# Output projection of a hybrid encoder step: the row and column splits moved into an earlier tile's wait, and a second half that starts with kept weight columns

## The chip, the core and the metric

The kernel runs on one core of a Trainium2 chip. The metric is the device time of one execution in microseconds (us), the median of several runs. Five engines work side by side and meet only at semaphores: PE (TensorE, matrix products into eight PSUM banks), DVE (VectorE), ACT (ScalarE), POOL (GpSimd) and SP (SyncE, which here issues the transfers).

## What is computed

One layer of a streaming encoder for 576 tokens (512 of a prompt, 64 of a sample) of width 1024. The output projection, `W_out` below, is what the change touches.

```python
proj = rmsnorm(x, norm1_w) @ w_in
o_r, new_shift, new_wkv = rwkv7_mixer(proj[..., :R_PROJ], ...)
o_m, new_conv, new_ssm = mamba2_mixer(proj[..., R_PROJ:], ...)
h = x + jnp.concatenate([o_r, o_m], axis=-1) @ w_out
h = h + peer_ffn(rmsnorm(h, norm2_w), ...)
y = rmsnorm(h, final_norm_w)
```

## The kernel before

**Four stages.** The input projection (to about 250 us), the two mixers (to 517 us), the second half of the output projection with the second norm (to 569 us), then routing and experts, which is products on PE almost without a gap (to the end).

**Three products for one.** A float32 product is made of three: an operand is split into a high part, which ACT copies, and a low part, the rest, which DVE or POOL subtracts. `three_products` (L121 to L125) issues high by high, low by high, high by low.

**The mixers** take the tokens in five tiles, 0 to 4; tile 4 holds 64 tokens and is the last. Each engine runs the same list of parts (`tile_parts`, L640): for tile i, B1, the levels L1 to L5 (L6 for full tiles), and B5; between the levels stand parts of the next tile (A) and of the one before (C). A level is a chain: PE makes `q`, DVE masks it into `level` (L1475), PE makes `x` from it, ACT takes that (L1265), and the next level begins. B5 solves for the new state; B1 of the next tile waits for that state (`b_fence`). PE's results go through the eight banks in the order of `mixer_jobs` (L668).

**The output projection, first half.** It is `om @ W_out`, with `om` (named `res_x`) of 1024 rows, worked on as eight row blocks (`dt`), and `W_out` as eight columns of 128 (`c`). The first 288 tokens, tiles 0, 1 and a part of 2, are projected inside tile 4's parts, in gaps. ACT splits the rows high at the end of B1 of tile 4 (L1317), DVE low in level 1 (`wout_o_lo`, L1582). A column's split (`out_split_high` L863, `out_split_low` L867) goes into one of four places, c % 4, that other tiles have given up. `out_piece(p)` (L869) multiplies half a column, rows 0 to 3 or 4 to 7, in 12 products; `out_add` (L882) adds it to x on DVE (L890). There are 16 pieces, wo0 to wo15; `out_pieces` (L661) says in which part each stands. SP loads the columns and x (`out_loads`, L950).

**Second half** (`project_out`, L1662), tokens 288 to 575, after the last tile. ACT and DVE split the rows (L1739, L1763); all eight columns are loaded again (L1690) and split by ACT (L1694) and by DVE (columns 0 and 1) or POOL (2 to 7; L1698). PE takes columns 0 to 7. Beside that the second norm runs: squares of half 0 (ACT, L334), their sum (DVE, L340), PE's column sum (`pe_sums`, L345 and L347), root (L351), inverse (L293), scaled rows `n_y` (L300), their high (L288) and low part (L307); then the same for half 1 as PE gives its columns (L1772). POOL also splits the first two weights of the stage that follows (L218).

Of the kernel before, what the change touches and what calls it, by code (L numbers as in the profile page):

```python
# [33 lines left out]
P = 128  # L34
# [284 lines left out]
class AddNorm(HalfNorm):  # L319


    def __init__(self, core, ctx, name, acts, which, bank):
        HalfNorm.__init__(self, core, ctx, name, acts, which, bank)
        self.added = core.norm_sems[2]

# [3 lines left out]
    def act_square(self, act, half, dt):  # L329
        if dt >= 3:  # L330
            act.wait_ge(self.added, half * (DT - 2) + dt - 2)
        elif half and dt:
            act.wait_ge(self.summed, self.b16 + 1)
        act.activation(self.slot(half, dt), self.x(half, dt), ACT.Square).then_inc(self.squared, 1)  # L334
# [326 lines left out]
def out_pieces(part, i):  # L661

    if i == NT - 1:
        return {"L2": (0, 1), "L3": (2, 3), "L4": (4, 5), "L5": (7, 8), "B5": (9,), "C1": tuple(range(10, 16))}.get(part, ())
    return (6,) if (part, i) == ("C4", NT - 2) else ()


def mixer_jobs():  # L668
# [4 lines left out]
    for part, i in tile_parts():  # L673
# [15 lines left out]
        if part == "B5":  # L689
            one[3:3] = pieces  # L690
# [48 lines left out]
def mix(core, params, rows_of_tile, om):  # L739
# [10 lines left out]
    with ExitStack() as ctx:  # L750
# [95 lines left out]
        LAST = NT - 1  # L846

# [90 lines left out]
        with nc.Block() as block:  # L938
            @block.sync
            def _(sp):  # L940
# [9 lines left out]
                def out_loads(sp):  # L950
# [29 lines left out]
            def _(pe):  # L980
# [105 lines left out]
                def b1(i, tok, T, rc, xc):  # L1086
# [11 lines left out]
                    if T == P:  # L1098
                        lo, hi = slice(0, HALF_T), slice(HALF_T, P)
                        o = [b.start(pe, f"al{e}", i) for e in range(2)]  # L1100
                        for q in range(4):
                            for e in range(2):
# [3 lines left out]
                                if q == 3:  # L1106
                                    b.finish(ins)

# [70 lines left out]
                def b5(i, tok, T, rc, xc):  # L1179
# [29 lines left out]
                    b.finish(ins)  # L1209
                    pe.wait_ge(om_rdy, i + 1)  # L1210
# [16 lines left out]
                    for p in out_pieces("B5", i):  # L1227
                        out_piece(pe, p)
# [6 lines left out]
                    b.finish(to_state(so, bh, us, False))  # L1235

# [21 lines left out]
            def _(act):  # L1258
# [46 lines left out]
                def b1(i, tok, T, rc, xc):  # L1305
# [49 lines left out]
                def b5(i, tok, T, rc, xc):  # L1355
# [5 lines left out]
                    take("om", i, om[:, 4:8, tok:tok + T], 4 * T)  # L1361
                    take("u", i, us[0:T], 512)
# [89 lines left out]
            def _(dve):  # L1452
# [91 lines left out]
                def b1(i, tok, T, rc, xc):  # L1544
                    b_fence(dve, i)

                    for e in range(2):
                        es = slice(e * HD, (e + 1) * HD)
                        TT(s0d[es, :, e, :], st[es, frm[i]], bc(dec2[es, i % 2, :, 0], 2, [HD, 4, HD]),
                           ALU.mult).then_inc(s0d_rdy, 1)  # L1550

                    for e in range(2):
                        in_blocks(f"m{e}", i, T, inv[0:T, e, 0], C_LEV)
                    for e in range(2):
# [6 lines left out]
                        TT(x, x, bc(cst[0:T, C_IDB:C_IDB + HALF_T], 1, [T, 12, HALF_T]), ALU.add).then_inc(first_rdy, 1)  # L1561

# [11 lines left out]
                def level(n):  # L1574
                    def run(i, tok, T, rc, xc):
                        for e in range(2):
                            in_blocks(f"q{n}{e}", i, T, pq[0:T, e], C_LEV + n * HALF_T)
                        if i == LAST and n == 1:
                            b.wait_taken(dve, "mz", LAST)
                            for dt in range(DT):  # L1580
                                dve.wait_ge(core.o_high, dt + 1)
                                dve.tensor_tensor(o_lo[:, dt], om[:, dt, 0:HALF], o_hi[:, dt].bitcast(F32),  # L1582
                                                  ALU.subtract).then_inc(core.o_low, 1)
                        if i == LAST:
                            for c in {1: (0,), 2: (1,), 3: (2,), 4: (3, 4), 5: (5, 6)}[n]:
# [33 lines left out]
                def b5(i, tok, T, rc, xc):  # L1619
                    if i == LAST:  # L1620
                        out_split_low(dve, 7)
                    for p in out_pieces("B5", i):
                        out_add(dve, p)
# [38 lines left out]
def project_out(core, acts, norm, following, u):  # L1662
# [3 lines left out]
    with ExitStack() as ctx:  # L1666
        KEPT = DT - 2
        more_h = core.sb("wout_wh", [P, KEPT, DT * P], F32R, ctx=ctx)
        more_l = core.sb("wout_wl", [P, KEPT, DT * P], F32R, ctx=ctx)
# [5 lines left out]
        def raw(c):  # L1675
            return u.raw[:, c % 4 // 2, c % 2]

        def wh(c):
            return u.hi[:, c] if c < 2 else more_h[:, c - 2]

        def wl(c):
            return u.lo[:, c] if c < 2 else more_l[:, c - 2]
# [17 lines left out]
        def sp_out(sp):  # L1700
            for c in range(4):
                load(sp, c)
            for n in range(4):
                sp.wait_ge(low, DT + 2 * n + 2)
                sp.dma_start(acts.x[:, 2 * n:2 * n + 2, cols], a["x"][:, 2 * n:2 * n + 2, cols]).then_inc(core.x_in[n], 16)
            for c in range(4, DT):
# [3 lines left out]
            sp.wait_ge(w_low, 2 * DT)  # L1710

        def pool_out(pool):
            pool.wait_ge(w_low, DT + 2)
            for c in range(2, DT):
# [5 lines left out]
        def pe_out(pe):  # L1720
            for c in range(DT):
                pe.wait_ge(w_low, DT + c + 1)
                if c >= 4:
                    pe.wait_ge(added, c - 3)
                for dt in range(DT):
                    if c == 0:
                        pe.wait_ge(low, DT + dt + 1)
                    w = slice(dt * P, (dt + 1) * P)
                    ins = three_products(pe, bank(c), wh(c)[:, w], wl(c)[:, w], acts.hi[:, dt, cols],
                                         acts.lo[:, dt, cols], dt == 0, dt == DT - 1)  # L1730
                ins.then_inc(done, 1)
                if c == 1:
                    norm.pe_sums(pe, 0)

        def act_out(act):
            for dt in range(DT):
                if dt == 6:
                    split_high(act, 0)
                act.activation(acts.hi[:, dt, cols], om[:, dt, cols], ACT.Copy).then_inc(high, 1)  # L1739
            split_high(act, 1)  # L1740
# [1054 lines left out]
```

## Time and profile before

| | us |
|---|---|
| median of 3 runs | 2471.6 |
| lowest, highest | 2470.35, 2476.43 |
| the profiled execution | 2467.47 |
| its span, first to last instruction | 2465.7 |
| PE busy | 2377.1 (96%) |
| DVE, ACT, POOL busy | 1575.9, 958.1, 615.3 |

The profiled execution is 4.1 us under the median; the instruction span lies 1.8 us inside it. A busy share over the whole span says little here, since 1896 us of it are the last stages. What the change can move lies between 428 and 570 us, and there the engines wait for one another.

### The profile page before, as it was taken

The numbers are of one execution on the slowest core, as the hardware profiler recorded it, in microseconds if no ns is written. First come the engines' busy times: TensorE is split into PE (matmuls) and PEld (weight loads), VectorE is DVE, ScalarE is ACT, GpSimd is POOL, SyncE is SP. The second block draws the span as 40 slices with busy tenths as digits, with TensorE's granted clock in tenths as the row PEclk, the third lists the DMA queues.
The fourth block names the chain that finished last, engine by engine and source line by source line (L and its number), as shares of the span: only waits on it lengthen the run. The fifth ranks groups of instructions, "written<-read, shape, count | busy, mean of one in ns | idle before, by whom it ended". The sixth has DMA issues, their size and how long they took to land.

```text
span 2465.7 us, 50425 instructions
## 1 busy us (share of the span) xinstructions
PE 2377.1 (96%) x20030; PEld 2326.6 (94%) x20030; DVE 1575.9 (64%) x2908; ACT 958.1 (39%) x1858; POOL 615.3 (25%) x302
## 2 busy tenths in 40 slices
PE   8997888889999999999999999999999999999998
PEld 7996777888999999999999999999999999999998
DVE  5545666567798959999454445444554455777776
ACT  4335554343333338999422222222222222222222
POOL 2434444233555551111311222112221120000000
PEclk9998999799999999999999999999999999999999
DMA  4441111242333334767623332323323323545451
GB/s 174 139 131 41 28 28 32 71 160 66 107 106 107 106 108 156 226 205 243 238 97 104 113 109 102 104 96 112 123 88 103 112 99 100 173 167 188 169 169 68
DMA packets 166351, 300.24 MB, mean 122 GB/s; under 512 B 12176, under 2 KB 103632, under 8 KB 162008
## 3 DMA queue, kind: packets, MB, share of 16 engines
q1 hardware_dynamic: 166232, 298.57, 36.4%
q8 instruction: 85, 1.39, 0.2%
q14 instruction: 34, 0.28, 0.0%
HBM read 234.23 MB, written 64.31 MB: 121 GB/s over the span
## 4 chain that ended last, share of the span: by engine, by line
PE 74%; DVE 2%; issue 1%; POOL 0%; ACT 0%; DMA 0%; SPq 0%; DVEq 0%; ACTq 0%; POOLq 0%
PE banks L123 23%; PE banks L125 23%; PE banks L124 23%; PE banks L2179 5%; PE banks L1882 1%; POOL u_low L2058 0%; DVE n_sq L340 0%; DVE n_y L300 0%; DVE gates_in L2568 0%; DMA u_raw<-arg_w_out 0%; DMA q_raw<-arg_w_q 0%; DVE res_lo L307 0%; DVE n_inv L293 0%; DVE gelu_out L2564 0%; DVE onehot_pairs L2267 0%
## 5 line engine op out<-in xcount | busy, mean ns | idle before, releaser
L123 PE MATMUL banks<-w_high,v_high 128*128 128x288 f32 x2048 | 604.0, 295 | 0.4
L125 PE MATMUL banks<-w_high,v_low 128*128 128x288 f32 x2048 | 604.3, 295 | 0.0
L124 PE MATMUL banks<-w_low,v_high 128*128 128x288 f32 x2048 | 602.9, 294 | 0.0
L123 PE MATMUL banks<-res_hi,u_high 128*128 128x288 f32 x1456 | 441.8, 303 | 10.0 <-DVE u_low L1698 7.1
L124 PE MATMUL banks<-res_lo,u_high 128*128 128x288 f32 x1456 | 429.9, 295 | 0.0
L125 PE MATMUL banks<-res_hi,u_low 128*128 128x288 f32 x1456 | 429.8, 295 | 0.0
L123 PEld LDWEIGHTS banks<-w_high,v_high 128*128 128x128 f32 x2048 | 384.1, 188 | 3.7 <-DVE w_low L2481 3.7
L125 PEld LDWEIGHTS banks<-w_high,v_low 128*128 128x128 f32 x2048 | 384.2, 188 | 0.0
L124 PEld LDWEIGHTS banks<-w_low,v_high 128*128 128x128 f32 x2048 | 384.1, 188 | 0.1
L2505 DVE TENSOR_TENSOR res_x<-banks,res_x 128x288 f32<-128x288 f32 x496 | 218.0, 454 | 250.3 <-PE banks L125 250.3
L2058 POOL TENSOR_TENSOR u_low<-u_raw,u_high 128x1024 fp32r<-128x1024 f32 x71 | 181.4, 2555 | 684.5 <-ACT u_high L2054 684.5
L2392 ACT ACTIVATE v_high<-v_raw 128x1024 fp32r<-128x1024 f32 x128 | 135.3, 1059 | 459.4 <-PE banks L125 459.4
L2476 DVE TENSOR_TENSOR gated<-gelu_out,gates_in 128x576 f32<-128x576 f32 x128 | 156.9, 1225 | 212.6 <-ACT gelu_out L2449 189.1
L123 PEld LDWEIGHTS banks<-res_hi,u_high 128*128 128x128 f32 x1456 | 274.7, 189 | 10.5 <-DVE u_low L1698 7.3
L124 PEld LDWEIGHTS banks<-res_lo,u_high 128*128 128x128 f32 x1456 | 274.7, 189 | 0.0
L125 PEld LDWEIGHTS banks<-res_hi,u_low 128*128 128x128 f32 x1456 | 274.0, 188 | 0.0
L123 PE MATMUL banks<-res_hi,q_wh 128*128 128x288 f32 x864 | 257.4, 298 | 0.4
L125 PE MATMUL banks<-res_hi,q_wl 128*128 128x288 f32 x864 | 254.9, 295 | 0.0
L124 PE MATMUL banks<-res_lo,q_wh 128*128 128x288 f32 x864 | 254.8, 295 | 0.0
L2481 DVE TENSOR_TENSOR w_low<-gated,w_high 128x576 fp32r<-128x576 f32 x128 | 189.0, 1477 | 54.6 <-ACT w_high L2441 54.6
L2267 DVE TENSOR_TENSOR onehot_pairs<-numbers,cur_keys 128x896 f32<-128x896 f32 x144 | 195.4, 1357 | 14.5 <-PE banks L2179 13.7
L2396 DVE TENSOR_TENSOR v_low<-v_raw,v_high 128x1024 fp32r<-128x1024 f32 x128 | 156.6, 1225 | 43.5 <-ACT v_high L2392 43.5
(391 smaller groups left out, 4213.8 us busy)
## 6 DMA issues: line engine op xcount, KB each, us to landing
v_raw<-arg_v SPq DMA_DIRECT2D x128, 512.0 KB, 3.8
scratch_gates<-gate_stage SPq DMA_DIRECT2D x18, 2048.0 KB, 7.8
gates_in<-scratch_gates SPq DMA_DIRECT2D x32, 1152.0 KB, 7.0
u_raw<-arg_u SPq DMA_DIRECT2D x35, 1024.0 KB, 5.6
q_raw<-arg_u SPq DMA_DIRECT2D x38, 512.0 KB, 3.6
scratch_hidden<-gelu_ahead SPq DMA_DIRECT2D x56, 288.0 KB, 2.3
gelu_out<-scratch_hidden SPq DMA_DIRECT2D x56, 288.0 KB, 2.9
in_raw<-arg_w_in SPq DMA_DIRECT2D x25, 512.0 KB, 4.6
```

What stands on the lines that cost most here:

```text
L123: pe.matmul(out, ah, bh, start=first, stop=False)
L124: pe.matmul(out, ah, bl, start=False, stop=False)
L125: return pe.matmul(out, al, bh, start=False, stop=last)
L1882: ins = pe.matmul(bank[0:T, (n % 4) * P:(n % 4 + 1) * P], qT[:, c % 2, tok:tok + T], keys[:, c % 2, :], start=True, stop=True)
L2058: pool.tensor_tensor(self.lo[:, jj % 2], self.raw[:, jj // 2, jj % 2], self.hi[:, jj % 2].bitcast(F32), ALU.subtract).then_inc(self.low, 1)
L2179: ins = pe.matmul(core.psum[:, g % BANKS, t * P:(t + 1) * P], pair[:, g % SLOTS, t, :], pair[:, g % SLOTS, FOUR + t, :], start=True, stop= ...
L2267: dve.tensor_tensor(pair[:, g % SLOTS, 0:n, :], bc(iota[:, :], 1, [P, n, N_KEYS]), bc(cur[:, g].rearrange("p a t -> p (a t)")[:, 0:n], 2, ...
L2392: act.activation(vh[:, q], v_raw[:, q], ACT.Copy).then_inc(v_high, 1)
L2396: dve.tensor_tensor(vl[:, q], v_raw[:, q], vh[:, q].bitcast(F32), ALU.subtract).then_inc(v_low, 1)
L2476: dve.tensor_tensor(prod[:, jj % 2, :], gelu[:, jj % 2, :], gates[:, par, :, jj], ALU.mult).then_inc(prod_done, 1)
L2481: dve.tensor_tensor(wl[:, par, jj, :], prod[:, jj % 2, :], wh[:, par, jj, :].bitcast(F32), ALU.subtract).then_inc(w_low, 1)
L2505: dve.tensor_tensor(x, core.psum[:, 4 + k % 4, 0:HALF], x, ALU.add).then_inc(out_added, 1)
```

## The change

Rows and column 0 of the first half are split in B5 of tile 3, where DVE waits for PE, no longer in B1 and L1 of tile 4. Pieces wo0 and wo1 stand at the end of B5 of tile 3 and of B1 of tile 4; L3 and L4 have one piece less, B5 of tile 4 one more and C1 one less. Column 1 is split in B1 (ACT) and L1 (DVE) of tile 4 where it was L2; columns 2 to 7 stay in their levels.

In the second half the columns 6 and 7 are not loaded and split again but used where the first half left them, and PE begins with them. Rows and columns go in the order 6, 7, 0 to 5. Columns 0 to 2 are loaded while the mixers still run, into a place that lies where `u.raw` will lie. All six remaining columns are split low by POOL. The first norm's column sum stands after PE's third column where it stood after the second.

```diff
 def out_pieces(part, i):
-    if i == NT - 1:
-        return {"L2": (0, 1), "L3": (2, 3), "L4": (4, 5), "L5": (7, 8), "B5": (9,), "C1": tuple(range(10, 16))}.get(part, ())
-    return (6,) if (part, i) == ("C4", NT - 2) else ()
+    return {NT - 2: {"B5": (0,), "C4": (6,)},
+            NT - 1: {"B1": (1,), "L2": (2, 3), "L3": (4,), "L4": (5,), "L5": (7, 8), "B5": (9, 10),
+                     "C1": (11, 12, 13, 14, 15)}}.get(i, {}).get(part, ())
...
+                    sp.wait_ge(core.wout_low, DT)
+                    job_done(sp, "wo9", LAST)
+                    for c in range(3):
+                        sp.dma_start(raw_ahead[:, c + 1], a["w_out"][c]).then_inc(core.wout_loaded[c], 16)
...
@@ ScalarE, B1, level and B5 @@
                     if i == LAST:
-                        a_over(act, LAST)
-                        b.wait_taken(act, "or", 2)
-                        b.wait_taken(act, "om", 2)
-                        for dt in range(DT):
-                            act.activation(o_hi[:, dt], om[:, dt, 0:HALF], ACT.Copy).then_inc(core.o_high, 1)
-                        out_split_high(act, 0)
+                        out_split_high(act, 1)
...
-                            for c in {2: (1,), 3: (2,), 4: (3, 4), 5: (5, 6)}.get(n, ()):
+                            for c in {3: (2,), 4: (3, 4), 5: (5, 6)}.get(n, ()):
...
                     take("om", i, om[:, 4:8, tok:tok + T], 4 * T)
+                    if i == LAST - 1:
+                        a_over(act, LAST)
+                        b.wait_taken(act, "or", 2)
+                        b.wait_taken(act, "om", 2)
+                        for dt in range(DT):
+                            act.activation(o_hi[:, dt], om[:, dt, 0:HALF], ACT.Copy).then_inc(core.o_high, 1)
+                        out_split_high(act, 0)
                     take("u", i, us[0:T], 512)
...
@@ VectorE, level and B5 @@
-                        if i == LAST and n == 1:
-                            b.wait_taken(dve, "mz", LAST)
-                            for dt in range(DT):
...
-                            for c in {1: (0,), 2: (1,), 3: (2,), 4: (3, 4), 5: (5, 6)}[n]:
+                            for c in {1: (1,), 3: (2,), 4: (3, 4), 5: (5, 6)}.get(n, ()):
                                 out_split_low(dve, c)
...
+                    if i == LAST - 1:
+                        b.wait_taken(dve, "mz", LAST)
+                        for dt in range(DT):
+                            dve.wait_ge(core.o_high, dt + 1)
+                            dve.tensor_tensor(o_lo[:, dt], om[:, dt, 0:HALF], o_hi[:, dt].bitcast(F32),
+                                              ALU.subtract).then_inc(core.o_low, 1)
+                        out_split_low(dve, 0)
...
@@ second half @@
+OUT_ORDER = (DT - 2, DT - 1, *range(DT - 2))
...
         def wh(c):
+            if c >= AGAIN:
+                return core.wout_kept[c - AGAIN][0]
             return u.hi[:, c] if c < 2 else more_h[:, c - 2]
...
         def pool_out(pool):
-            pool.wait_ge(w_low, DT + 2)
-            for c in range(2, DT):
+            for c in range(AGAIN):
                 split_low(pool, c)
...
-            for c in range(DT):
-                pe.wait_ge(w_low, DT + c + 1)
-                if c >= 4:
-                    pe.wait_ge(added, c - 3)
-                for dt in range(DT):
+            for k, c in enumerate(OUT_ORDER):
+                if c < AGAIN:
+                    pe.wait_ge(w_low, DT + c + 1)
+                if k >= 4:
+                    pe.wait_ge(added, k - 3)
+                for n, dt in enumerate(OUT_ORDER):
...
-                if c == 1:
+                if k == 2:
                     norm.pe_sums(pe, 0)
```

On DVE, from the end of B1 to level 1 of tile 4, this stood before (L1582 and L867 are the row splits and column 0's, L1638 begins C1 of tile 3):

```order
L1561 TENSOR_TENSOR mT_inv_blocks<-mT_inv_blocks,shape_constants 64x768
L1475 TENSOR_TENSOR level<-banks,shape_constants 64x256 x2
L1582 TENSOR_TENSOR wout_o_lo<-res_x,wout_o_hi 128x288 x8
L867 TENSOR_TENSOR wout_lo_a<-pm_in,wout_hi_a 128x1024
L1638 TENSOR_REDUCE small_b<-o_tok 128x8
L1639 TENSOR_SCALAR small_b<-small_b 128x8
```

And now, first B5 of tile 3 with the start of B1 (L1650 and L879 are the moved splits, L902 adds wo0), then the same stretch as above (L902 adds wo1, L879 splits column 1):

```order
L1566 TENSOR_TENSOR segments<-segments,cb_masked 64x4x64 x2
L1650 TENSOR_TENSOR wout_o_lo<-res_x,wout_o_hi 128x288 x8
L879 TENSOR_TENSOR wout_lo_a<-pm_in,wout_hi_a 128x1024
L1657 TENSOR_TENSOR state_tmp<-banks,s_mid_pairs 64x256 x2
L1660 TENSOR_TENSOR wkv_states<-state_tmp,decay_cols 128x256
L1573 TENSOR_TENSOR s_mid_pairs<-wkv_states,decay_cols 64x4x64 x2
L902 TENSOR_TENSOR res_x<-banks,res_x 128x288
```

```order
L1587 TENSOR_TENSOR mT_inv_blocks<-mT_inv_blocks,shape_constants 64x768
L902 TENSOR_TENSOR res_x<-banks,res_x 128x288
L1499 TENSOR_TENSOR level<-banks,shape_constants 64x256 x2
L879 TENSOR_TENSOR wout_lo_b<-dA_rows,wout_hi_b 128x1024
L1667 TENSOR_REDUCE small_b<-o_tok 128x8
```

Eight subtractions have left level 1 for the place ahead of `state_tmp`, and an addition has come into level 1.

On ACT, the second half up to the root of the first norm, before (L1739 rows, L1694 columns, L334 squares, L214 the next stage's weights):

```order
L1739 ACTIVATE res_hi<-res_x 128x288 x6
L1694 ACTIVATE u_high<-u_raw 128x1024 [waits wout_loaded0]
L1739 ACTIVATE res_hi<-res_x 128x288 x2
L1694 ACTIVATE u_high<-u_raw 128x1024 [waits wout_loaded1]
L1694 ACTIVATE wout_wh<-u_raw 128x1024 [waits wout_loaded2]
L334 ACTIVATE n_sq<-res_x 128x288 x3
L334 ACTIVATE n_sq<-res_x 128x288 [waits norm_added] x5
L1694 ACTIVATE wout_wh<-u_raw 128x1024 [waits wout_loaded3]
```

And now:

```order
L1773 ACTIVATE res_hi<-res_x 128x288 x8
L1730 ACTIVATE u_high<-wout_raw_ahead 128x1024 [waits wout_loaded0]
L1730 ACTIVATE u_high<-wout_raw_ahead 128x1024 [waits wout_loaded1]
L1730 ACTIVATE wout_wh<-wout_raw_ahead 128x1024 [waits wout_loaded2]
L335 ACTIVATE n_sq<-res_x 128x288 x3
L335 ACTIVATE n_sq<-res_x 128x288 [waits norm_added] x5
L1730 ACTIVATE wout_wh<-u_raw 128x1024 [waits wout_loaded3]
```

After the squares three columns are left to split where there were five, and no row split stands behind a column's load.

## Rows read from the trace of the kernel before

**Rows 1.** Busy time by stretch: stretch, length, then per engine busy us (instructions); granted clock, DMA.

```profile
428.80:446.30 17.50, 15.24 (x120) 14.63 (x117) 5.78 (x9) 2.77 (x5) 3.32 (x3) 0.70 0.01 1
446.30:461.00 14.70, 12.15 (x133) 11.43 (x133) 11.14 (x24) 7.23 (x16) 0.00 (x0) 0.54 0.26 75
472.20:494.10 21.90, 21.90 (x237) 20.31 (x236) 13.92 (x23) 8.63 (x15) 13.23 (x10) 1.00 0.30 97
494.10:517.20 23.10, 19.63 (x205) 18.44 (x204) 12.61 (x25) 3.54 (x7) 4.38 (x3) 1.00 0.07 23
569.50:2465.70 1896.20, 1881.88 (x14325) 1871.83 (x14325) 1241.57 (x2342) 705.90 (x1343) 405.33 (x158) 1.00 0.40 132
```

**Rows 2.** PE timeline, B1 of tile 4: start, us, operation, [idle before <- releaser].

```profile
446.30 1.09 PE L1092 MATMUL banks<-ident,a_r_hat 64*128 64x64 f32 x8 [1.57 <-DVE state_tmp L1628]
452.14 1.11 PE L1082 MATMUL banks<-mT_inv_blocks 64*64 64x64 f32 x8 [1.89 <-DVE mT_inv_blocks L1561]
```

**Rows 3.** PE in two half microseconds where its clock fell: busy us (instructions), granted clock, DMA.

```profile
442.50:443.00 0.50, 0.50 (x6) 0.79 0.00 0
466.50:467.00 0.50, 0.50 (x3) 0.69 0.09 33
```

**Rows 4.** PE timeline: products of wo1 and of wo2, the second and the last each.

```profile
466.64 0.40 PE L124 MATMUL banks<-wout_o_lo,wout_hi_a 128*128 128x288 f32 x1
469.00 0.44 PE L125 MATMUL banks<-wout_o_hi,wout_lo_a 128*128 128x288 f32 x1
472.40 0.29 PE L124 MATMUL banks<-wout_o_lo,wout_hi_b 128*128 128x288 f32 x1
473.72 0.29 PE L125 MATMUL banks<-wout_o_hi,wout_lo_b 128*128 128x288 f32 x1
```

**Rows 5.** DVE in level 1 of tile 4, and PE where level 2 waits.

```profile
455.35 3.02 DVE L1582 TENSOR_TENSOR wout_o_lo<-res_x,wout_o_hi 128x288 fp32r<-128x288 f32 x8
464.39 0.68 PE L1082 MATMUL banks<-level,mT_inv_blocks 64*64 64x64 f32 x8 [1.62 <-DVE level L1475]
```

**Rows 6.** Level 3 of tile 4: PE's q, DVE's split of column 2.

```profile
471.14 1.09 PE L1082 MATMUL banks<-mT_inv_blocks 64*64 64x64 f32 x16
472.80 1.21 DVE L867 TENSOR_TENSOR wout_hi_lo_c<-pm_in,wout_hi_lo_c 128x1024 fp32r<-128x1024 f32 x1
```

**Rows 7.** PE's gap in B5 of tile 4, and DVE's last adds.

```profile
498.43 0.46 PE L1241 MATMUL banks<-ident,y_mamba 64*128 64x64 f32 x4 [2.13 <-POOL y_mamba L1437]
514.30 2.67 DVE L890 TENSOR_TENSOR res_x<-banks,res_x 128x288 f32<-128x288 f32 x6
```

**Rows 8.** Start of the second half: ACT's row and column splits, PE.

```profile
517.27 2.11 ACT L1739 ACTIVATE res_hi<-res_x 128x288 fp32r<-128x288 f32 x6 [0.99 <-PEq L938]
530.22 3.88 ACT L1694 ACTIVATE wout_wh<-u_raw 128x1024 fp32r<-128x1024 f32 x4
523.00 0.61 PE L123 MATMUL banks<-res_hi,u_high 128*128 128x288 f32 x1 [7.14 <-DVE u_low L1698]
```

**Rows 9.** POOL and DVE in the second half.

```profile
524.90 2.36 POOL L1698 TENSOR_TENSOR wout_wl<-u_raw,wout_wh 128x1024 fp32r<-128x1024 f32 x1 [25.52 <-DVE u_low L1698]
531.34 12.05 POOL L1698 TENSOR_TENSOR wout_wl<-u_raw,wout_wh 128x1024 fp32r<-128x1024 f32 x5 [4.07 <-ACT wout_wh L1694]
543.35 4.96 POOL L218 TENSOR_TENSOR q_wl<-q_raw,q_wh 128x1024 fp32r<-128x1024 f32 x2
543.39 2.65 DVE L340 TENSOR_TENSOR n_sq<-n_sq 128x288 f32<-128x288 f32 x1
545.97 3.08 DVE L300 SCALAR_TENSOR_TENSOR n_y<-res_x,norms,n_inv 128x288 f32<-128x288 f32 x2
```

**Rows 10.** The chain that ended last, second half: start, us, what.

```profile
525.30 2.29 DVE n_sq L340
529.86 0.45 ACT n_sq L334
569.47 0.40 PE banks L123
```

More of the change, by code:

```diff
@@ L324, in __init__ @@
         self.added = core.norm_sems[2]
+        self.rows = [tuple(range(DT)), OUT_ORDER]
     def slot(self, half, dt):
@@ L333, in act_square @@
             act.wait_ge(self.summed, self.b16 + 1)
-        act.activation(self.slot(half, dt), self.x(half, dt), ACT.Square).then_inc(self.squared, 1)
+        act.activation(self.slot(half, dt), self.x(half, self.rows[half][dt]), ACT.Square).then_inc(self.squared, 1)
     def dve_add(self, dve, half, dt):
@@ L689, in mixer_jobs @@
         if part == "B5":
-            one[3:3] = pieces
+            if i == NT - 1:
+                one[3:3] = pieces[1:]
+                one[1:1] = pieces[:1]
+            else:
+                one += pieces
+        elif part == "B1":
+            one += pieces
         elif part[0] == "C":
@@ L846, in mix @@
         LAST = NT - 1
+        core.wout_kept = [(w_hi[n], w_lo[n]) for n in (2, 3)]
+        core.wout_raw_ahead = raw_ahead
         def job_done(eng, name, i):
@@ L1107, in b1 @@
                                     b.finish(ins)
+                    for p in out_pieces("B1", i):
+                        out_piece(pe, p)
                 def s1(i, tok, T, rc, xc):
@@ L1700, in sp_out @@
         def sp_out(sp):
-            for c in range(4):
-                load(sp, c)
+            load(sp, 3)
             for n in range(4):
+                pair = slice(OUT_ORDER[2 * n], OUT_ORDER[2 * n] + 2)
                 sp.wait_ge(low, DT + 2 * n + 2)
-                sp.dma_start(acts.x[:, 2 * n:2 * n + 2, cols], a["x"][:, 2 * n:2 * n + 2, cols]).then_inc(core.x_in[n], 16)
-            for c in range(4, DT):
+                sp.dma_start(acts.x[:, pair, cols], a["x"][:, pair, cols]).then_inc(core.x_in[OUT_ORDER[2 * n] // 2], 16)
+            for c in range(4, AGAIN):
                 load(sp, c)
@@ L1745, in act_out @@
                 split_high(act, c)
             following.split_high(act, 0)
-            for c in range(DT):
-                act.wait_ge(added, c + 1)
-                norm.act_square(act, 1, c)
-                if c == 1:
+            for k in range(DT):
+                act.wait_ge(added, k + 1)
+                norm.act_square(act, 1, k)
+                if k == 2:
                     norm.act_root(act, 0)
-                if c == 2:
                     following.split_high(act, 1)
-                if 3 <= c < 7:
-                    for dt in range(2 * c - 6, 2 * c - 4):
+                if 3 <= k < 7:
+                    for dt in range(2 * k - 6, 2 * k - 4):
@@ L1756, in act_out @@
                         norm.act_high(act, 0, dt)
         def dve_out(dve):
-            for dt in range(DT):
-                if dt == 6:
-                    split_low(dve, 0)
-                dve.wait_ge(high, DT + dt + 1)
+            for n, dt in enumerate(OUT_ORDER):
+                dve.wait_ge(high, DT + n + 1)
                 dve.tensor_tensor(acts.lo[:, dt, cols], om[:, dt, cols], acts.hi[:, dt, cols].bitcast(F32),
                                   ALU.subtract).then_inc(low, 1)
-            split_low(dve, 1)
@@ L1766, in dve_out @@
             for dt in range(1, DT - 1):
                 norm.dve_add(dve, 0, dt)
-            for c in range(DT):
+            for k, c in enumerate(OUT_ORDER):
                 x = acts.x[:, c, cols]
                 dve.wait_ge(core.x_in[c // 2], 48)
-                dve.wait_ge(done, c + 1)
-                dve.tensor_tensor(x, bank(c), x, ALU.add).then_inc(added, 1)
-                if c >= 2:
-                    norm.dve_add(dve, 1, c - 1)
-                if c == 2:
+                dve.wait_ge(done, k + 1)
+                dve.tensor_tensor(x, bank(k), x, ALU.add).then_inc(added, 1)
+                if k >= 2:
+                    norm.dve_add(dve, 1, k - 1)
+                if k == 2:
@@ L2681, in build @@
         x = core.sb("res_x", [P, DT, TOK])
+        with ExitStack() as place:
+            core.sb("below_raw", [P, 2, DT, TOK], ctx=place)
+            raw_ahead = core.sb("wout_raw_ahead", [P, 4, DT * P], ctx=place)
         with ExitStack() as both:
```

62 lines of the change are left out of this document (35 added, 27 removed).

## The prediction, made before the changed kernel ran

> **What bounds the kernel now.** I read the busy time by stretch first [rows 1]. From 569.5 us to the end PE is busy 1881.9 of 1896.2 us at the full clock: that stage neither gains nor loses by this change, it only begins earlier or later. All that counts is when PE's dense work starts, at 569.47 us in the chain of waits [rows 10]. Ahead of it lie a stretch at the low clock (446.3 to 461.0, granted clock 0.54 of full speed, that is nearly all at 1.2 GHz), one in which PE has no gap (472.2 to 494.1, busy 21.90 of 21.90, at 2.4 GHz) and the second half (from 517.2). Then I read the timelines of these three, engine by engine, for the last arrival at each wait.
>
> In tile 4 PE waits in level 2 for DVE's mask, 1.62 us at 464.39; DVE is late because it spends 3.02 us on the row splits and has C1 of tile 3 behind them [rows 5]. In levels 3 to 5 PE's own products are the bound. In the second half PE starts 5.7 us after ACT, at 523.00 against 517.27 [rows 8], but PE's start isn't what the end hangs on: the chain runs over the square sums on DVE, ACT's column splits, POOL's low splits, then DVE again [rows 9, 10].
>
> **The price of a piece.** Twelve products. In wo1 ten steps take 469.00 - 466.64 = 2.36 us, 0.236 each; in wo2 473.72 - 472.40 = 1.32, 0.132 each [rows 4]. So a piece costs 2.8 us at 1.2 GHz and 1.6 at 2.4 GHz.
>
> **Part by part, first half.** Plus is a gain.
>
> (a) *Moved splits and wo0, wo1.* The row splits and column 0's go to B5 of tile 3; from 428.8 to 446.3 DVE is busy 5.78 and ACT 2.77 of 17.5 us [rows 1], waiting for PE. ACT gets 8 x 0.35 + 1.0 = 3.8 us more [rows 8], DVE 3.0 + 1.2 [rows 5, 6], ahead of instructions that wait for PE anyway: price nothing. wo0 then fills the 1.57 us for which PE waits for the state [rows 2]. The clock has just fallen, at 442.8 [rows 3], so it costs 2.8 us and B1 starts up to 1.3 late; at the full clock, nothing. wo1 fills a wait of 1.89 [rows 2]: 0 to 1.0 late. DVE, the bound of this level, loses 3.0 us of row splits (column 1's split takes the place of column 0's), gets 0.45 for wo1's addition, and starts 0 to 1.3 later. Net 1.2 to 2.5 at PE's wait in level 2. PE with no gaps left may come to 2.4 GHz already in B1, low throughout before: then the transposes and block products ahead of DVE, 446.30 to 452.14 - 1.89 = 450.25 [rows 2], shorten by up to 1.9, and it is 4.4. I take +2.2, near the upper end of the two without a faster clock, since denser work makes a rise likelier. What is queued behind wo0 on PE is all of B1, and DVE and ACT wait for it; the bound above is theirs too.
>
> (b) *Level 2.* Before, the clock fell at 466.7, after that wait [rows 3], and wo1 ran low: 2.8 - 1.6 = 1.2 us lost. PE's wait now is shorter, or longer when the clock was up before. 0 to +1.2; I take half, +0.6.
>
> (c) *Level 3.* One piece less (1.6), but the one that stays, wo4, stands right behind q and needs column 2, which DVE splits in this same level. PE's q begins at 471.14 and is through at 472.16; the split runs 472.80 to 474.01 [rows 6]. A new wait of 1.85 us on PE, with x of level 3 and all later PE work behind it, and ACT and DVE waiting for x. So +1.6 - 1.85, about -0.2. If the gap makes the clock fall again, 1.2 is lost on a piece and some 0.4 on the level products around it, as after the 1.62 us wait; after a gap of 2.13 in B5 the clock stayed, 1.00 over that stretch [rows 1, 7]. One fall for two such gaps would make it -0.2 - 0.8 = -1.0; since PE is denser around this one I take -0.4, with ends -1.8 and -0.2.
>
> The Trainium skill's page "TensorE: Matmul & The Clock Gate", section "HAM oscillation — how this bites in real kernels", speaks against (c): waits between groups of products throttle the clock again, and each next group starts cold. By it (c) would be -1.8 and the total 7.25; the rows show one fall for two such gaps, and the sum goes by them.
>
> (d) *Level 4.* One piece less, nothing new late: PE dense. +1.6. The `or` transposes behind wo6 wait for POOL, which DVE starts earlier by the same amount (behind one addition less).
>
> (e) *B5 of tile 4.* wo9 goes into the wait of 2.13 before `om` [rows 7] and costs 1.6: hidden. Its cover is POOL's chain; without it 1.6 would be lost.
>
> (f) *C1.* DVE ends the stage with six additions, 2.67 us [rows 7]; now five: +0.45.
>
> First half: 2.2 + 0.6 - 0.4 + 1.6 + 0.45 = 4.45. Low end 1.2 + 0 - 1.8 + 1.6 + 0.45 = 1.45, high end 4.4 + 1.2 - 0.2 + 1.6 + 0.45 = 7.45.
>
> **Part by part, second half.** Times from ACT's first instruction (517.27 before). The early loads go out on SP behind wo9, ahead of the six pieces wo10 to wo15, so at least 72 x 0.132 = 9.5 us before the stage ends; before, a load with both its splits was through within the 5.7 us to PE's start [rows 8]. On SP only the stores of the states stand behind them. Price nothing. PE begins some 5 us earlier, and with its first additions waiting for DVE's square sums anyway, that alone gives nothing. What gives is POOL's and ACT's order. Before: POOL splits one column from 7.6 (524.90), waits, then five from 14.1 to 26.1, then two of the next stage to 31.0 [rows 9]. DVE's first square sum met POOL's first split and took 2.29 instead of 0.47 [rows 10]; the sum at 543.39 (2.65) and the `n_y` at 545.97 met the last two [rows 9]. So a DVE instruction with both operands in SBUF waits for the whole POOL instruction that runs, and DVE's final stretch begins when POOL ends: that end is the term.
>
> After: ACT's eight row copies end at 2.8, three columns (3.88 / 4 = 0.97 each [rows 8]) at 3.8, 4.75, 5.7; POOL splits them 3.8 to 11.1 (2.4 each). DVE's first sum may go at 6.5, meets the second split and waits to 8.6; the next meets the third, to about 11.2; from POOL's pause on the rest runs as before, where 527.26 to the last square at 529.86 took 2.6 with one sum more: last square at 13.2, done 13.65. ACT's fourth column is there at 14.6, POOL does three more (3 x 2.41) and the next stage's two (4.96): end at 26.85. Against 31.05: **+4.2**. The root of the first norm now stands behind one square more (0.4); POOL's end covers it. Bounds: if the sums weren't held up, POOL would go on without pause from 3.8 and end at 23.2: +7.8. One collision more, as the three splits begin 3.8 us earlier: 4.2 - 2.4 = +1.8.
>
> The page "SBUF — State Buffer" of the Trainium skill has it that DVE with two SBUF inputs and a POOL instruction that reads SBUF exclude each other, whoever starts first for its whole length; by it this term is 4.2, without it 7.8. The rows agree (2.29 and 2.65 where 0.47 is usual), and it goes against the gain, since three splits now lie under the square sums and not one.
>
> **Sum.** 4.45 + 4.2 = 8.65, ends 3.25 and 15.25. The profiled execution, 2467.47, would come to 2458.8; it lies 4.1 under the median, and I carry the gain over: 2471.6 - 8.65 = **2462.9**.
>
> **Rivals.** *POOL's early splits collide once more* than I count (second half +1.8): 2471.6 - 6.25 = 2465.4. For it: ACT's row copies, with DVE behind them, end at 2.8, POOL starts at 3.8. Chance 0.12. *The first half gives only its low end*, waits for wo0, wo1 and wo4 eating what goes: 1.45 + 4.2 = 5.65, 2466.0. For it: 1.2 GHz when wo0 and wo1 come, three new places where PE waits or others wait for it. Against: each fills a wait that exists. Chance 0.18. *The sums are not held up* (+7.8): 2471.6 - 12.25 = 2459.4. Against it stand the long rows [rows 9, 10]; 0.10. *Slower*: the new wait in level 3 throws the clock to 1.2 GHz and it stays there through the stretch that is pure PE work. Each us at the low clock loses half; 17.3 us of it use up the 8.65, and beyond that it is slower; were PE's 21.9 us of full-clock work [rows 1] all done low, 21.9 are lost: 2471.6 - 8.65 + 21.9 = 2484.9. For it: after 442.8 it stayed low into the stretch to 461.0 (0.54 of 14.7 us, so about 17 us in all). Against: there PE had gaps, here it has pieces. Chance 0.05. The forecast: 0.55.
>
> **How the numbers follow.** 0.3% of the time, 7.4 us, is about what a measurement of this kernel can tell from no change. The forecast's own spread (6.5 to 11.5) lies above that nine times in ten: 0.50, with the third rival and a little of the others 0.62 faster. Slower 0.05, the rest, 0.33, same. The range takes in the first three rivals and the 1.2 us between median and lowest run: 2457.5 to 2468.5.
>
> **What would show it.** In the changed profile: PE without idle time at the end of B5 of tile 3 and in B1; the wait in level 2 ending about 2 us earlier; a new PE wait of 1.5 to 2 us right before the first product with `wout_hi_lo_c`; the second half's first ACT instruction 4 to 5 us earlier; PE starting 1 us behind it; POOL's eight splits there ending 26 to 27.5 us behind it, and the dense stage 47.5 to 48.5 behind it where it was 52.2. It is wrong if DVE's sums show no long instructions, if POOL's end doesn't move, or if the last stage itself changes length.

## The result, and the profile after

| | before | after |
|---|---|---|
| median of 9 runs each | 2471.6 | 2458.95 |
| lowest, highest | 2468.65, 2477.14 | 2453.53, 2465.79 |
| ratio after / before, 95% interval | | 0.9941 [0.9926, 0.9955] |
| the profiled execution, its span | 2467.47, 2465.7 | 2458.95, 2457.2 |
| PE's dense work begins | 569.47 | 560.93 |

The change is faster, by 14.6 us by the ratio and 12.65 by the medians. Over all comparisons of this study, on several chips, the means are 2472.4 (100 runs of before; 12 more, `b_again` below, would make the gain 12.25) and 2460.4 (20 of after): 12.0 us, 95% interval 9.8 to 14.2. The forecast was 8.65. The two profiled executions differ by 8.5, as if every term had been right; that agreement was luck, as will be seen.

The changed kernel by stretch (stretch, length, busy us and instructions of PE, PEld, DVE, ACT, POOL; granted clock, DMA), to be held against [rows 1]:

```profile
441.60:445.40 3.80, 3.80 (x30) 3.51 (x29) 2.11 (x5) 0.60 (x1) 0.00 (x0) 0.58 0.36 124
445.40:459.05 13.65, 11.20 (x157) 10.13 (x157) 11.39 (x25) 3.33 (x7) 0.00 (x0) 1.00 0.12 40
467.21:482.90 15.69, 15.69 (x136) 14.72 (x137) 5.59 (x11) 5.00 (x9) 12.07 (x9) 0.67 0.32 101
560.90:2457.20 1896.30, 1881.92 (x14325) 1871.87 (x14325) 1241.59 (x2342) 706.12 (x1343) 405.19 (x158) 1.00 0.39 132
```

The last stage has not changed: 1896.3 us, busy 1881.9. B1 and level 1 of tile 4 now run at the full clock (1.00 where [rows 1] have 0.54), and levels 3 and 4, which had the full clock there, partly run at the low one (0.67).

PE's waits in the changed kernel (start, us, operation, [idle before <- releaser]), to be held against [rows 2, 5, 7]:

```profile
451.91 0.68 PE L1098 MATMUL banks<-mT_inv_blocks 64*64 64x64 f32 x8 [1.05 <-DVE mT_inv_blocks L1587]
459.05 0.68 PE L1098 MATMUL banks<-level,mT_inv_blocks 64*64 64x64 f32 x8 [0.74 <-DVE level L1499]
467.21 0.40 PE L123 MATMUL banks<-wout_o_hi,wout_hi_lo_c 128*128 128x288 f32 x1 [1.83 <-DVE wout_hi_lo_c L879]
494.37 0.46 PE L1263 MATMUL banks<-ident,y_mamba 64*128 64x64 f32 x4 [0.33 <-POOL y_mamba L1461]
```

The 1.57 before B1 is gone, 1.89 has become 1.05 at most, 1.62 in level 2 has become 0.74, 2.13 ahead of `om` has become 0.33. The new wait before wo4 is there with 1.83 us (1.85 forecast).

The second half in the timelines of the engines that [rows 8, 9] show; first ACT:

```profile
512.70 2.77 ACT L1773 ACTIVATE res_hi<-res_x 128x288 fp32r<-128x288 f32 x8 [1.57 <-PEq L950]
```

DVE there, its square sums, its first long scaling and the second inverse:

```profile
519.02 7.35 DVE L341 TENSOR_TENSOR n_sq<-n_sq 128x288 f32<-128x288 f32 x6 [2.80 <-ACT n_sq L335]
534.68 2.64 DVE L341 TENSOR_TENSOR n_sq<-n_sq 128x288 f32<-128x288 f32 x1
537.24 3.08 DVE L300 SCALAR_TENSOR_TENSOR n_y<-res_x,norms,n_inv 128x288 f32<-128x288 f32 x2
552.62 1.95 DVE L293 RECIPROCAL n_inv<-n_root 128x288 f32<-128x288 f32 x1 [2.91 <-ACT n_root L352]
```

POOL there, its last three column splits and the two of the next stage:

```profile
527.31 7.35 POOL L1734 TENSOR_TENSOR wout_wl<-u_raw,wout_wh 128x1024 fp32r<-128x1024 f32 x3 [3.51 <-ACT wout_wh L1730]
534.63 4.95 POOL L218 TENSOR_TENSOR q_wl<-q_raw,q_wh 128x1024 fp32r<-128x1024 f32 x2
```

POOL ends 26.88 us behind ACT's first instruction (26.85 forecast), PE's dense work begins 48.23 behind it (47.5 to 48.5 forecast).

### The profile page after: what moved, and what is told of

Same layout as the page of the kernel before. It is cut to its first block, busy times and chain, and to the rows that moved or that the text cites. A ratio compares the mean times of both kernels' runs of the same rounds, so it can differ in the third digit from the quotient of the medians.

```text
span 2457.2 us, 50418 instructions
## 1 busy us (share of the span) xinstructions
PE 2376.6 (97%) x20030; PEld 2324.5 (95%) x20030; DVE 1565.7 (64%) x2906; ACT 955.8 (39%) x1856; POOL 615.6 (25%) x302
## 4 chain that ended last, share of the span: by engine, by line
PE 75%; DVE 2%; issue 1%; ACT 1%; POOL 0%; DVEq 0%; ACTq 0%; POOLq 0%
PE banks L123 23%; PE banks L125 23%; PE banks L124 23%; PE banks L2209 5%; PE banks L1912 1%; DVE n_sq L341 0%; POOL u_low L2088 0%; DVE n_y L300 0%; DVE gates_in L2598 0%; DVE res_lo L307 0%; DVE n_inv L293 0%; DVE gelu_out L2594 0%; ACT wout_wh L1730 0%; DVE onehot_pairs L2297 0%; ACT res_hi L1773 0%
```

## Where the time varies: three traces of each kernel

I cut the path into four segments, at copies that ACT makes of PE's results and at DVE's second inverse: A from the copy of `u_sol`, the solution that B5 of tile 3 finds, to that of x2 in tile 4 (the `x` of level 2; this holds B1 and level 1), B to the copy of y in B5 of tile 4 (levels 3 to 5), C to ACT's first instruction of the second half (the rest of B5, and C1), D to the second inverse of that half. From there to the end nothing changes (1904.5 us, in some executions of both kinds of kernel 1906.1).

| us | A | B | C | D |
|---|---|---|---|---|
| before, three traces | 24.90, 24.72, 24.67 | 30.77, 29.27, 29.26 | 20.93, 26.14, 26.14 | 43.88, 44.47, 44.74 |
| after, three traces | 21.28, 21.33, 21.29 | 32.06, 27.49, 32.08 | 20.41, 20.35, 20.41 | 39.92, 39.92, 39.25 |
| gain, means | 3.5 | -0.8 | 4.0 | 4.7 |
| forecast, its terms | 2.2 (a) | 1.8 (b, c, d) | 0.45 (e, f) | 4.2 |

The means add up to 11.4, near the 12.0 of the runs. The first pair alone gives 3.6 - 1.3 + 0.5 + 4.0 = 6.8, and 1.7 us lie ahead of the segments (`u_sol` is copied at 440.67 before and at 438.95 after), where the clock was low for 7 us in the one trace and not in the other: together the 8.5 that looked like a confirmation. Ahead of the segments the change cost nothing: ACT makes 3.8 us of splits more there, and in each of the three traces `u_sol`'s copy still waits for PE (0.26 us at the least). But over the 17 traces of this study that copy lies anywhere from 436.8 to 448.4 us, a spread as wide as the whole gain, so the totals of two single traces say little; the segments leave this out. The big miss is C. Busy time by stretch (columns as above) for A, B and C in the third trace of before:

```profile
448.37:473.04 24.67, 18.50 (x196) 17.28 (x197) 16.90 (x37) 8.42 (x19) 0.00 (x0) 0.65 0.23 70
473.04:502.30 29.26, 29.22 (x336) 26.98 (x333) 18.00 (x31) 13.15 (x20) 15.22 (x11) 1.00 0.27 92
502.30:528.44 26.14, 23.47 (x180) 22.26 (x180) 10.87 (x22) 2.75 (x7) 2.83 (x3) 0.74 0.06 21
```

The same in the second trace of after:

```profile
445.17:466.50 21.33, 18.21 (x220) 16.81 (x221) 15.14 (x32) 4.53 (x10) 0.00 (x0) 0.92 0.26 88
466.50:493.99 27.49, 25.66 (x313) 23.84 (x310) 15.99 (x27) 13.17 (x20) 15.33 (x11) 1.00 0.23 78
493.99:514.34 20.35, 17.66 (x180) 16.51 (x180) 10.86 (x22) 2.75 (x6) 2.87 (x3) 1.00 0.29 104
```

In C the granted clock is 0.74 in the one and 1.00 in the other, for the same 180 PE instructions. The first trace of before has 1.00 there too, and from that one trace the prediction took the stretch as safe:

```profile
496.34:517.27 20.93, 17.43 (x180) 16.59 (x180) 10.86 (x22) 2.75 (x6) 2.96 (x3) 1.00 0.08 26
```

B is where the change lost time, in its first trace and its third, with the clock at 0.84 (the first):

```profile
460.23:492.29 32.06, 30.23 (x313) 28.02 (x310) 14.96 (x27) 13.04 (x20) 15.84 (x11) 0.84 0.21 67
```

Four more runs show this spread: each kernel twice again, unchanged.

> The kernel before once more, unchanged, for a second trace and for the granted clock of each of its runs. Theory 1 (the terms of the prediction are right and the trace that they were read from was a lucky one): the runs spread over some 8 us and follow the clock, about 2.5 us for each 0.001; the median lies near 2472, above the 2467.5 of the first trace. Then in this trace PE's dense work of the last stage begins 2 to 5 us later than 569.5, and the time lies in stretches at the low clock in the mixer. Theory 2 (a term of the sum is too small): this trace agrees with the first within 1 us, and the runs of before don't spread more than 0.1%.

Measured: ratio 1.0008 [0.9994, 1.0022], runs from 2470.05 to 2478.27; the end 3.0 us later than in the first trace by the span. Behind a wait of 1.99 us ahead of `om` the clock is low from 496.0 to 510.5. Theory 1 in its main point, but the slope is 1.6 us per 0.001 of granted clock over all runs of before, not 2.5.

> The changed kernel once more, unchanged. Theory 1 (terms right, spread by the clock): ratio 0.993 to 0.997 to before, dense work begins between 555 and 565 us, and where it differs from 560.9 the difference lies in stretches at the low clock between 0 and 515 us. Theory 2 (a term too small, same in every run): ratio 0.9935 to 0.995, dense work at 560.9 within 1 us.

Ratio 0.9948 [0.9928, 0.9968]; dense work at 562.6. This trace has the 1.83 us wait in level 3 and no fall behind it.

> The kernel before, unchanged, for a third trace: where the clock is low. If the fall in B1 comes with the waits there, it is low from about 442 to 460 as in the other two. If the fall behind the wait ahead of om is chance of the execution, it is there or not; where it is, C1 is longer by 2 to 5 us (26.1 from the copy of y to the second half in the second trace, 20.9 in the first).

A run of 2479.53. The clock was low from 450.5 to 468.0, in B1 as expected, and from 505.0 to 519.0, behind a wait of 2.00 us ahead of `om`.

> The changed kernel, unchanged, for a third trace: 20.3 us from the copy of y in tile 4 to the second half, at the full clock, as in both others; 21.3 from the copy of u_sol in tile 3 to that of x2; level 3 and 4 either at the full clock (17.5 us from x3 to y) or low for some 10 us (21.05).

A run of 2464.53. As expected; B was 32.08, the clock low from 474.5 to 485.0 behind the wait of level 3.

## Experiments

**The halves alone.** The first has the diff's parts in `out_pieces`, `mixer_jobs` and the mixer's engines, the second those in `project_out`, the norm's order and the early loads.

> The first half of the change alone (splits and pieces moved in the mixer); the second half of the output projection as in the kernel before, with all columns loaded and split again. Theory 1: -4.45 us against before (ratio 0.9982), first ACT instruction of the second half at about 512.7, dense work 52.2 behind it. Theory 2a (the term that is too small lies in the mixer, which loses less to the low clock in the average run): -9 to -10 us (0.996). Theory 2b (it lies in the second half): -4.5.

> The second half of the change alone: columns 6 and 7 kept, three columns loaded ahead, the order that begins with the kept ones; the mixer's pieces and splits as before. Theory 1: -4.2 us against before (0.9983), POOL's last split ends 26.9 us behind ACT's first instruction of the stage (31.0 before), dense work 48.2 behind it (52.2 before). Theory 2a: -4 to -5. Theory 2b (the missing gain lies here): -8 to -10 (0.9963), with the dense work 43 to 45 us behind.

First half: 0.9968 [0.995, 0.9986], that is 7.9 us; second half: 0.9981 [0.9963, 0.9998], 4.7 us. The second half is as forecast: POOL ends 26.81 behind ACT's first instruction, D is 39.86. So the missing gain is to be looked for in the mixer, theory 2a; these runs alone don't settle it, since the first half's interval, 3.5 to 12.4 us, takes in the 4.45 forecast too.

**Is it the wait ahead of `om`?** First the gap put back into the changed kernel:

```diff
-"B5": (9, 10), "C1": (11, 12, 13, 14, 15)
+"B5": (9,), "C1": (10, 11, 12, 13, 14, 15)
...
-                    if i == LAST:
-                        out_piece(pe, out_pieces("B5", i)[0])
                     pe.wait_ge(om_rdy, i + 1)
...
```

> The changed kernel with wo9 back behind u in B5 of tile 4 and wo10 back in C1, so that PE waits about 2 us ahead of om again. Theory C: in a part of the executions the clock falls there, and from the copy of y to the second half 24 to 26 us go by instead of 20.3; on average 2 to 4 us slower than the changed kernel, ratio to before 0.996 to 0.9975. Theory P: 0.45 us slower (one addition more at the end of C1), ratio as the changed kernel's, 0.994 to 0.995.

Ratio 0.9971 [0.9955, 0.9987]; its 12 runs lie 4.4 us (1.0 to 7.7) above the 20 of the changed kernel. PE's timeline at `om`:

```profile
492.74 0.69 PE L1260 MATMUL banks<-ident,y_mamba 64*128 64x64 f32 x4 [2.10 <-POOL y_mamba L1458]
```

Segment C of the same kernel, busy time by stretch:

```profile
490.68:516.00 25.32, 21.86 (x180) 20.70 (x180) 10.85 (x22) 2.75 (x7) 2.93 (x3) 0.80 0.23 83
```

25.32 instead of 20.4, clock 0.80, and the 1.0 to 7.7 leaves out the 0.45 of theory P: theory C. Then the gap filled in the kernel before, first with wo9 alone, which moves from behind u to ahead of `om`:

```diff
...
+                    for p in out_pieces("B5", i):
+                        out_piece(pe, p)
                     pe.wait_ge(om_rdy, i + 1)
...
-                    for p in out_pieces("B5", i):
-                        out_piece(pe, p)
                     b.wait_taken(pe, "u", i)
```

> The kernel before with one thing changed: wo9 stands ahead of om in B5 of tile 4, in PE's wait of 2.0 to 2.1 us, and no longer behind u. Theory C (that wait lets the clock fall in some executions, and the pieces of C1 then run at 1.2 GHz: low from 496.0 to 510.5 in the second trace of before, not at all in the first): full clock from B5's y of tile 4 to the end of C1 in this trace, 20.5 to 21.5 us from the copy of y to the second half's first ACT instruction (20.9 and 26.1 in the two traces of before), and 2 to 3.5 us gained over the mean of the runs, less about 0.6 for the wait for u's copy that wo9 covered: ratio 0.9988 to 0.9995. Theory P (the prediction's term e: the wait is covered, filling it gives nothing): ratio 1.000, and stretches at the low clock are as likely as before.

Ratio 0.9987 [0.9973, 1.0]. The gap only moved: 0.28 us ahead of `om`, but 0.68 at u's copy, and there the clock was low from 504.4 to 511.2. C is 22.20, not the 20.5 to 21.5 of theory C. PE's waits there, from its timeline:

```profile
499.66 0.46 PE L1241 MATMUL banks<-ident,y_mamba 64*128 64x64 f32 x4 [0.28 <-POOL y_mamba L1437]
504.29 1.79 PE L1191 MATMUL banks<-u_sol,rbT 64*64 64x64 f32 x15 [0.68 <-ACT u_sol L1265]
```

So both gaps filled, by wo9 and wo10, and nothing else changed in the kernel before:

```diff
-"B5": (9,), "C1": tuple(range(10, 16))
+"B5": (9, 10), "C1": tuple(range(11, 16))
...
+                    for p in out_pieces("B5", i)[:1]:
+                        out_piece(pe, p)
                     pe.wait_ge(om_rdy, i + 1)
...
```

> The kernel before with B5 of tile 4 as in the changed kernel and nothing else: wo9 in the wait ahead of om, wo10 behind u, C1 with five pieces. If the gaps on PE in B5 are what throws the clock down in C1: full clock there, 20.2 to 20.5 us from the copy of y to the second half (20.9 to 26.1 in four traces that have the wait, 22.2 with the gap at u), and 2.5 to 5 us faster than before on average, ratio 0.998 to 0.999. By the prediction's terms e and f: 0.45 us, ratio 0.9998.

Segment C of this kernel, busy time by stretch:

```profile
490.67:510.91 20.24, 17.65 (x180) 16.50 (x180) 11.56 (x23) 2.75 (x6) 2.84 (x2) 1.00 0.08 27
```

Ratio 0.9981 [0.9968, 0.9993], 4.7 us, and C at the full clock in 20.24. This one edit brings 4.7 us (1.7 to 7.9 by the interval) of the change's 12, where terms (e) and (f) had 0.45. Over all traces: with the wait of about 2 us ahead of `om` the clock fell in C in four of five (before's three, the second half alone, `om_gap`), with both waits filled in none of eleven.

**Do the pieces or the freed DVE bring the clock up in B1?** The changed kernel with the splits where the change has them, wo0 to wo5 where they were:

```diff
-NT - 2: {"B5": (0,), "C4": (6,)}, NT - 1: {"B1": (1,), "L2": (2, 3), "L3": (4,), "L4": (5,), ...
+NT - 2: {"C4": (6,)}, NT - 1: {"L2": (0, 1), "L3": (2, 3), "L4": (4, 5), ...
...
```

> The changed kernel with wo0 and wo1 back in level 2 and wo2 to wo5 in levels 3 and 4 (as in the kernel before), while the row splits and column 0's stay in B5 of tile 3: PE waits again at the end of B5 of tile 3 (1.6 us) and in B1 (1.9 us). Theory A (the two pieces in these waits are what brings the clock up in B1: low for 17.5 us in three traces of before, for 4 us in the three traces with the pieces there): the clock stays low through B1 and level 1, and from the copy of u_sol in tile 3 to that of x1 in tile 4 some 15.6 us go by instead of 14.85, to that of x2 about 24 to 25 instead of 21.3; on average 2 to 4 us slower than the changed kernel. Theory S (DVE's freedom from the row splits gives the gain by itself, the prediction's main term): x2 is at 21.3 to 22.5, and the kernel is at most 1.5 us slower.

Segment A of this kernel, busy time by stretch:

```profile
438.79:462.02 23.23, 18.47 (x196) 17.36 (x197) 14.59 (x30) 4.82 (x10) 0.00 (x0) 0.63 0.24 81
```

Ratio 0.9962 [0.9947, 0.9977], 3.4 us (0.1 to 6.7) above the changed kernel. A is 23.23 with the clock low for 17.5 us: of the 3.5 us that A gains, by this one trace about 1.5 comes with DVE's freedom and 2.0 with the pieces and the clock. Both theories hold a part; x2 came 0.8 us earlier than theory A had it.

**The wait in level 3.** wo4 behind x instead of ahead of it:

```diff
-one = [q ...] + pieces[:1]; one += [x ...] + pieces[1:]
+one = [q ...] + pieces[:n != 3]; one += [x ...] + pieces[n != 3:]
...
```

> The changed kernel with wo4 behind x in level 3 instead of ahead of it, so that PE doesn't wait 1.83 us there for column 2's low split. The wait for q's masks that wo4 covered comes back, 0.6 to 1.0 us. Prediction's term c: 0.8 to 1.2 us faster than the changed kernel. If the 1.83 us wait is what throws the clock down in levels 3 to 4 (10 us low in two of three traces that have it, none in the third): full clock through levels 3 and 4, 17.5 us from the copies of x3 to that of y as in the third trace (21.05 in the other two), 3 to 4.5 us faster than the changed kernel on average, ratio to before 0.993. If the clock falls by something else: 0.8 to 1.2 us, and the stretch is low here as well.

Ratio 0.9944 [0.9922, 0.9965], no gain that can be told. PE's waits behind q and behind wo6, from its timeline:

```profile
471.87 0.68 PE L1098 MATMUL banks<-level,mT_inv_blocks 64*64 64x64 f32 x8 [0.37 <-DVE level L1499]
484.81 0.66 PE L1263 MATMUL banks<-ident,o_tok 128*128 128x128 f32 x4 [1.50 <-POOL o_tok L948]
```

The 1.83 us are gone, and 1.50 come back at the `or` transposes, which wait for POOL. B is 27.90, no better than 27.49 with the wait where the clock stays up; what goes is the fall (32.1). My expectation of 0.8 to 1.2 us had missed this next bound. With the wait the clock fell in five of eight traces, for 10 us in three and 3.5 in two; without it in neither of two, nor in levels 3 and 4 of the seven traces whose kernels have the old pieces there.

**POOL's end in the second half.** The next stage's two low splits go from POOL to the end of DVE's row, where it waits 2.9 us for the second inverse:

```diff
 def pool_out(pool):
-            for c in range(2):
-                following.split_low(pool, c)
...
 def dve_out(dve):
+            for c in range(2):
+                following.split_low(dve, c)
```

> The changed kernel with the low splits of the next stage's first two columns on DVE, where it waits 2.9 us for the last square sum, instead of on POOL at the end of its row. Theory L (a DVE instruction with both operands in SBUF waits for the POOL instruction that runs): POOL ends 21.95 us behind ACT's first instruction of the stage instead of 26.9; the square sum of 2.64 and the n_y of 2.58 us come down to about 0.5; the second inverse begins 3.6 to 4.3 us earlier (36 behind instead of 39.9), with PE's products, which end 32.5 behind, the next bound. 3.6 to 4.3 us faster than the changed kernel. Rival (POOL's end is not the bound, PE's products are): less than 1 us.

DVE in this kernel, the sum that had met POOL's split and the second inverse:

```profile
530.72 0.45 DVE L341 TENSOR_TENSOR n_sq<-n_sq 128x288 f32<-128x288 f32 x1
545.99 1.95 DVE L293 RECIPROCAL n_inv<-n_root 128x288 f32<-128x288 f32 x1 [2.31 <-ACT n_root L352]
```

Ratio 0.9935 [0.9912, 0.9958]. The square sum of 2.64 us takes 0.45: theory L for the lock. But D is 37.24, 2.7 us gained and not 3.6 to 4.3. The cause stands in PE's timeline, the next stage's first product and the sums:

```profile
542.60 0.40 PE L123 MATMUL banks<-res_hi,q_wh 128*128 128x288 f32 x1 [2.87 <-DVE q_wl L218]
544.29 0.65 PE L346 MATMUL banks<-n_sq,ones 128*128 128x288 f32 x2
```

PE takes four rows of the next stage's first column ahead of the norm's sums, and that column now comes late. With the sums first:

```diff
+            norm.pe_sums(pe, 1)
             gemm.can_multiply(pe, 0)
...
-                if dt == 3:
-                    norm.pe_sums(pe, 1)
```

> The kernel with the next stage's two low splits on DVE, and in addition PE's sums of the second norm ahead of the next stage's first product instead of behind its fourth row (there they had to wait for that column's low split, 1.8 us after the last square sum). If that order was what kept 1.2 to 1.7 us of the 3.6 to 4.3 that had been expected: the second inverse begins 35 to 36 us behind ACT's first instruction of the stage (37.24 without, 39.9 in the changed kernel), 4 to 5 us faster than the changed kernel, ratio to before 0.992 to 0.994. If PE's late products are the bound: 37 as without.

> The kernel with the next stage's low splits on DVE and PE's sums of the second norm first, once more, for an interval of the version that would beat both kernels: 5 us faster than the changed kernel (second inverse 34.9 us behind ACT's first instruction instead of 39.9), ratio to before about 0.993. From x2 to y either 27.5 us or, where the clock falls in level 3, 32.1.

> The kernel with the next stage's low splits on DVE and PE's sums first, and in addition wo4 behind x in level 3. If the 1.83 us wait in level 3 is what lets the clock fall there in half of the traces: full clock through levels 3 and 4 again, 27.9 us from the copy of x2 to that of y as in the first trace without that wait, and 2 us faster on average than its neighbour, which has the wait (that one spends 27.5 us there where the clock stays, 32.1 where it falls). If it falls by other causes: 32 us or so in this trace, and no gain on average.

D is 34.87, 34.86 and 34.88 in the three: the 5 us are there. The ratios to before are 0.9942 [0.9921, 0.9962] and 0.9928 [0.9907, 0.9948] for the same kernel, and 0.9926 [0.9908, 0.9944] with wo4 behind x as well. Against the 20 runs of the changed kernel the first lies 4.3 us lower (0.8 to 7.7, 12 runs), the second 6.9 (3.8 to 10.0, 6 runs): by these means both versions beat both kernels. `both_late` has B at 27.90 with the clock up; `sums_again` has 28.91 with a fall of 3.5 us. That the wait in level 3 throws the clock is likely by these traces; that its removal is worth 2 us on average isn't settled (2453.5 against 2456.1 in the means).

## Why the prediction was right and wrong

- **Direction, places and second half: right.** Every wait it named is where it said, POOL's end was met within 0.03 us, the stage's length within 0.3. D gains 4.7 on average instead of 4.2, since before's first trace was the shortest of three there. POOL's early splits hold up two sums (7.35 for six), as counted, and `dve_tail` shows the mechanism by taking the collision away. The Trainium skill's page "SBUF — State Buffer", section "Who interferes with whom", cited in the prediction for this exclusion, is borne out by 2.64 against 0.45.
- **Term (e), the step that failed.** The prediction put wo9 in the wait of 2.13 us down as hidden, a term of nothing. That asked only what wo9 costs there, and not what the wait itself costs: a lower clock for what follows. It measured about 4 us with (f), by the traces, by `om_gap` and by `om_both`. Where the clock stays up, (e) and (f) are right: C is 20.93 with the wait and 20.4 in the changed kernel. The rest is the clock, 26.14 where it fell for longest. I had taken "the clock stayed, 1.00 over that stretch" [rows 1, 7] from one execution for a property of the kernel; it holds in one of five.
- **Term (a): mechanism right, size low.** 3.5 against 2.2; the clock does rise in B1, the case that I had named at 4.4 and not taken. It is low for 4 us there instead of 17.5 in every trace that has both pieces, but two of the ten fall again in level 1 (A 23.4).
- **Terms (b) to (d): too high.** -0.8 by three traces, about 0 by eight, against 1.8. The new wait was sized right (1.83 against 1.85), and where the clock stays up B gains the 1.8 (27.5 against the 29.3 of two traces of before). What was too small is the fall: (c) took 0.2 us for it, as if one of 1.6 us came in one execution of eight. It came in five traces of eight, and cost 4.6 us in three (32.1 against 27.5) and 1.4 in two (28.9). The low end, -1.8 for (c), was nearer.
- **The rule set aside.** The rows: behind the wait ahead of `om` the next products ran at 1.2 GHz in four of five traces. The Trainium skill's page "TensorE: Matmul & The Clock Gate", section "HAM oscillation — how this bites in real kernels", tells of a kernel in which waits between groups of products throttle the clock, so that each next group starts cold; there the waits are for transfers. These traces agree for waits of 2 us on another engine, though not in every execution. The prediction held the rule against (c) alone and overruled it by one trace. Applied to the wait that the change removes, it speaks for the gain.
- **The total.** 8.65 against 12.0 ± 2.2: (a) and (e) too low by 4.9, (b) to (d) too high by 2.6, D too low by 0.5: 11.4 by the traces. The predicted 2462.9 lies above the 2458.95 measured, which is inside the range; 2471.6 x 0.9941 = 2457.0 is not, by 0.5. The range began at 2457.5 although the sum's own high end, 15.25, leads to 2456.35.

## What to carry to other kernels

Price a wait on PE twice: the time it lasts, and the clock of what comes behind it; filling it with work that is due anyway can be worth more than its length (here about 4 us for a wait of 2). Where the clock moves, one trace is one draw: read two or three of the same kernel before a term is put at nothing, and compare segment by segment. When a wait is removed, look for the next late engine before counting its length as gained (POOL at the `or` transposes, the order on PE ahead of the sums).

## What was not expected of the hardware

- The granted clock of the whole execution tells the time of one kernel nearly alone: 1.6 us for each 0.001 in before (granted 0.976 to 0.987), 1.9 in after, correlation -0.93 and -0.94. The means are 0.9834 before and 0.9879 after: by the smaller slope 0.0045 x 1.6 per 0.001, some 7 of the 12 us, go with the clock (worked out, not shown).
- A wait as short as 0.68 us was followed by some 7 us at 1.2 GHz (`om_fill`, from its end at 504.29 on), while one of 2.13 was followed by none in the first trace of before. What decides between the two stays open.
